# Splitting the weights' low parts on VectorE, with a step order for each engine, in a two-layer stick-breaking and latent-attention step on one Trainium2 core

## The edit

- The low parts of the weights: in layer one DVE writes pieces 0, 2 and 3 of every group, and GpSimd piece 1 after DVE's piece 0. In the second layer's steps DVE writes all four. The groups between the layers, and the first one, stay as they were. DVE also writes the gated pair's low part.
- One order list for each of PE, ScalarE and DVE (GpSimd walks DVE's and takes from it only the powers and its piece), and a fourth for step -1.
- The scores of both heads of one block are issued one behind the other (letter D), into two banks, from the two halves of the partitions. The sample's scores are one product with a block-diagonal `qs`.
- The masks leave PE: the scan's second operation is now a maximum with a bfloat16 table (`seen`, `seen_s`) that is 1 where a key is not seen, in place of a bypass.
- `qkr` goes: the scaled q and k are written into `qkn` and multiplied there in place. On SP a step is now: piece 0 of the next load, the outputs, the cache, then pieces 1 to 3 (before: the load, the cache, the outputs).

```diff
+PE_A = [("C", 0), ("S", 0), ("C", 1), ("D", 0), ("X", 0), ("C", 2), ("X", 1), ("T", 0), ("D", 1), ("T", 1), ("O", 0),
+        ("C", 3), ("T", 2), ("M", 0), ("D", 2), ("O", 1), ("T", 3), ("X", 2), ("T", 4), ("D", 3), ("X", 3), ("G", 0),
+        ("X", 4), ("T", 5), ("T", 6), ("O", 2), ("Z", 0), ("T", 7), ("T", 8), ("O", 3), ("G", 1), ("O", 4)]
+ACT_A = [("W", 0), ("C", 0), ("W", 1), ("S", 0), ("C", 1), ("X", 0), ("W", 2), ("D", 0), ("T", 0), ("X", 1), ("C", 2),
+         ("D", 1), ("T", 1), ("T", 2), ("C", 3), ("M", 0), ("D", 2), ("X", 2), ("T", 3), ("X", 3), ("D", 3), ("T", 4),
+         ("G", 0), ("X", 4), ("T", 5), ("T", 6), ("T", 7), ("T", 8), ("G", 1), ("Z", 0), ("H", 0), ("W", 3)]
+DVE_A = [("C", 0), ("N", 0), ("C", 1), ("S", 0), ("N", 1), ("D", 0), ("O", 0), ("C", 2), ("W", 0), ("D", 1), ("C", 3),
+         ("N", 2), ("M", 0), ("N", 3), ("O", 1), ("D", 2), ("D", 3), ("O", 2), ("G", 0), ("O", 3), ("W", 1), ("V", 0),
+         ("W", 2), ("O", 4), ("G", 1), ("H", 0), ("W", 3)]
...
+            def score_a(p, par, k):
+
+                i = NT - 1 - k
+                pe.wait_ge(s_stay, UA * p + 2 * k + 1)
+                for h in range(2):
+                    u = 1 + 2 * k + h
+                    r = slice(h * HD, (h + 1) * HD)
+                    pe.matmul(SCR[(par + u) % 2][:, 0:(i + 1) * P], qkt[r, par, 0, i * P:(i + 1) * P],
+                              qkt[r, par, 1, 0:(i + 1) * P], start=True, stop=True).then_inc(s_score, 1)
...
             def rms_a(q, par, c):
                 sl = c % 2
                 pool.wait_ge(s_mean, NT * q + c + 1)
+                if begun(CA * q + c - 1):
+                    pool.wait_ge(s_dve_c, CA * q + c - 1)
...
+                    elif (what, n) == ("W", 1):
+                        if not (isinstance(p, int) and p < 0):
                             sem, count = last_reader(p + 2)
                             pool.wait_ge(sem, count)
-                        split_piece(p + 2, n, par, KD * 512)
-                    elif (what, n) == ("O", OA - 1) and att:
-                        out_lo(p)
+                        pool.wait_ge(s_lo, PIECES * (p + 2) + 1)
+                        split_piece(p + 2, 1, par, KD * 512)
...
+            def split_piece(g, j, slot, cols):
+
+                n = cols // PIECES
+                c = slice(j * n, (j + 1) * n)
+                dve.wait_ge(s_hi, PIECES * g + j + 1)
+                v.tensor_tensor(wlo[slot][:, c], raw[:, c], whi[slot][:, c].bitcast(F32),
+                                ALU.subtract).then_inc(s_lo, 1)
...
-                v.tensor_tensor_scan(out=left[0:r, ub, SEQ - n:SEQ][:, ::-1], data0=back, data1=back, initial=1.0,
-                                     op0=ALU.mult, op1=ALU.bypass).then_inc(s_left, 1)
+                mask = seen_s[0:r, :] if u == 0 else seen[:, SEQ - n:SEQ]
+                v.tensor_tensor_scan(out=left[0:r, ub, SEQ - n:SEQ][:, ::-1], data0=back, data1=mask[:, ::-1],
+                                     initial=1.0, op0=ALU.mult, op1=ALU.max).then_inc(s_left, 1)
...
             def step_d(p, par, att=True, ahead=True):
                 for what, n in order_d(p):
-                    if what in "QK" and ahead:
+                    if what == "W":
+                        g = p + G_D + 2
+                        if n == 0:
+                            sem, count = last_reader_d(p)
+                            dve.wait_ge(sem, count)
+                        split_piece(g, n, g % 2, COLS[g])
+                    elif what in "QK" and ahead:
```

More of the change, by code:

```diff
@@ L119 @@
           ("F", 5), ("T", 8), ("E", 6), ("F", 6), ("O", 2)]
-MX = sum(w == "X" for w, _ in STEP_A[:STEP_A.index(("M", 0))])
+MX = sum(w == "X" for w, _ in PE_A[:PE_A.index(("M", 0))])
 AHEAD = {"C", "M", "G", "X", "Z", "Q", "K", "Y", "N"}
@@ L193, in build @@
         g_col = keep("g_col", [P, 3, KD])
+        o_rope = at[0]
         o_rope = at[0]
@@ L445, in _, with load_group @@
         def _(sp):
-            def load_group(g, piece):
-                for j in range(PIECES):
+            def load_group(g, piece, js=range(PIECES)):
+                for j in js:
                     if not isinstance(g, int) or g:
@@ L548, in step @@
                 if isinstance(p, int) and p + 3 >= NP:
-                    load_late(p + 3)
+                    load_late(p + 3, [0])
                 else:
-                    load_pair(p + 3)
+                    load_pair(p + 3, [0])
+                if not last:
+                    outputs(p + 1, 1 - par)
                 if not (isinstance(p, int) and (p + 2 >= NP or p < 0)):
@@ L554, in step @@
                     cache_pair(p + 2, par)
-                if not last:
-                    outputs(p + 1, 1 - par)
+                if isinstance(p, int) and p + 3 >= NP:
+                    load_late(p + 3, [1, 2, 3])
+                else:
+                    load_pair(p + 3, [1, 2, 3])
             step(-1, 1)
@@ new lines, in score_s @@
+            def score_s(p, par):
+                if begun(UA * p - 1):
+                    pe.wait_ge(s_stay, UA * p - 1)
+                pe.wait_ge(s_xev, XA * (p + 1))
+                pe.matmul(SCR[par][0:2 * SMP, 0:SKEY], qs[:, par, :], kct[:, par, :],
+                          start=True, stop=True).then_inc(s_score, 1)
+            def score_a(p, par, k):
[6 more added lines that the diff above has]
+                              qkt[r, par, 1, 0:(i + 1) * P], start=True, stop=True).then_inc(s_score, 1)
@@ L775, in step_a @@
             def step_a(p, par, att=True, ahead=True):
-                for what, n in STEP_A:
+                for what, n in PE_A if att else START_A:
                     if what in AHEAD:
@@ L794, in step_a @@
                         if what == "S":
+                            score_s(p, par)
+                        elif what == "D":
                             score_a(p, par, n)
@@ L1303, in step_a @@
             def step_a(p, par, att=True, ahead=True):
-                for what, n in STEP_A:
+                for what, n in ACT_A if att else START_A:
                     if what in AHEAD:
@@ L1901, in step_a @@
             def step_a(p, par, att=True, ahead=True):
-                for what, n in STEP_A:
+                for what, n in DVE_A if att else START_A:
                     if what == "C" and ahead:
@@ L1908, in step_a @@
                         sums_a(p + 1, 1 - par, n)
+                    elif what == "N" and ahead:
                         scale_a(p + 1, 1 - par, n)
@@ L1913, in step_a @@
                         sample_sums(p + 2)
+                    elif what == "V" and ahead and not (isinstance(p, int) and p + 2 >= NP):
                         sample_norm(p + 2, par)
@@ L1916, in step_a @@
                         gate_a(p + 1, 1 - par, n)
+                    elif what == "W":
+                        if n == 0 and not (isinstance(p, int) and p < 0):
+                            sem, count = last_reader(p + 2)
+                            dve.wait_ge(sem, count)
+                        if n != 1:
+                            if n == 2:
+                                dve.wait_ge(s_lo, PIECES * (p + 2) + 2)
+                            split_piece(p + 2, n, par, KD * 512)
+                    elif what == "H" and att:
+                        out_lo(p)
                     elif what == "S" and att:
-                        weight_a(p, par, n)
+                        weight_a(p, par, 0)
+                    elif what == "D" and att:
+                        weight_a(p, par, 1 + 2 * n)
+                        weight_a(p, par, 2 + 2 * n)
                     elif what == "O" and att:
@@ L1922, in _ @@
             step_a(-1, 1, att=False)
+            dve.wait_ge(s_masks, 6)
             step_a(0, 0)
```

132 lines of the change are left out of this document (56 added, 76 removed), and 3 rows, old and new, of the table STEP_A.

## The program it belongs to

```python
def sb_attend(q, k, v, t0):
    z = einsum('bqhd,bkhd->bhqk', q, k) * (SB_HEAD_DIM ** -0.5)
    mask = tk[None, :] < tq[:, None]
    log_stay = where(mask, log_sigmoid(-z), 0.0)
    after = lax.cumsum(log_stay, axis=3, reverse=True) - log_stay
    w = where(mask, exp(log_sigmoid(z) + after), 0.0)
    return einsum('bhqk,bkhd->bqhd', w, v)
# layer: h = rms_norm(x); q, k, v, gate = split(h @ w_in, 4); q, k = rms_norm per head
# x = x + (silu(gate) * o) @ w_o ; new k and v are outputs
```

## Baseline

| what | value |
|---|---|
| three runs | 852.27, 853.41, 854.46 us (median 853.41) |
| the profiled execution's own time | 852.24 us |
| its span, first to last instruction | 850.4 us |
| granted clock of TensorE, mean over the span | 0.966 |
| weights and other input read | 50.88 MB |

### One profiled run, no edit

How to read it: one execution, slowest core, us unless ns; L and a number is a source line. 1 busy time by engine, 2 the same in 40 slices (tenths; PEclk the granted TensorE clock), 3 DMA queues, 4 the chain that set the end, 5 groups by cost and what they waited for, 6 DMA issues and landing times.

```text
span 850.4 us, 13744 instructions
## 1 busy us (share of the span) xinstructions
PE 798.2 (94%) x4807; PEld 643.6 (76%) x4807; DVE 445.3 (52%) x1032; ACT 332.6 (39%) x848; POOL 310.3 (36%) x262
## 2 busy tenths in 40 slices
PE   5889999999899999889999889999999999999996
PEld 4777887778787878656878878999777777765785
DVE  5647475766566675672145442115755555556322
ACT  7534342433333333341168343323344343446211
POOL 4546161525252443441123454434434232433100
PEclk9999999989998999869999999999999999999999
DMA  7541304040404040314022242221102002020211
GB/s 198 136 126 43 91 18 116 1 133 0 131 0 131 1 132 25 102 47 155 15 93 91 92 155 86 85 91 32 57 22 62 5 27 74 26 93 6 106 50 57
DMA packets 68283, 61.84 MB, mean 73 GB/s; under 512 B 7336, under 2 KB 55232, under 8 KB 68224
## 3 DMA queue, kind: packets, MB, share of 16 engines
q1 hardware_dynamic: 68224, 61.07, 23.2%
HBM read 50.88 MB, written 10.17 MB: 72 GB/s over the span
## 4 chain that ended last, share of the span: by engine, by line
PE 69%; issue 10%; DVE 10%; POOL 5%; ACT 3%; SPq 2%; DMA 1%; POOLq 0%; DVEq 0%; ACTq 0%
PE bank L436 14%; PE bank L438 13%; PE bank L437 13%; PE bank L735 3%; DVE left L1881 3%; PE bank L1036 3%; POOL rstd L1632 2%; PE bank L1080 2%; PE bank L1082 2%; PE bank L1081 2%; PE bank L747 2%; PE bank L771 2%; PE bank L1064 2%; DVE wgt L1886 2%; PE bank L1034 2%
## 5 line engine op out<-in xcount | busy, mean ns | idle before, releaser
L1567 POOL TENSOR_TENSOR wlo<-raw,whi 128x1024 fp32r<-128x1024 f32 (+3 forms) x80 | 192.0, 2408 | 129.4 <-ACT whi L1166 129.2
L436 PE MATMUL bank<-whi,hthi 128*128 128x384 f32 (+1 forms) x296 | 105.3, 356 | 1.8 <-DVE qkr L1836 1.5
L437 PE MATMUL bank<-wlo,hthi 128*128 128x384 f32 (+1 forms) x296 | 102.3, 346 | 0.0
L438 PE MATMUL bank<-whi,htlo 128*128 128x384 f32 (+1 forms) x296 | 102.3, 346 | 0.0
L1166 ACT ACTIVATE whi<-raw 128x1024 fp32r<-128x1024 f32 (+3 forms) x84 | 82.4, 1005 | 32.4 <-PE bank L438 31.0
L1881 DVE TENSOR_TENSOR_SCAN left<-stay 128x512 f32<-128x512 f32 (+4 forms) x72 | 76.5, 1062 | 18.9 <-ACT stay L1274 18.4
L436 PE MATMUL bank<-hthi,whi 128*128 128x272 f32 x256 | 78.0, 305 | 0.0
L437 PE MATMUL bank<-htlo,whi 128*128 128x272 f32 x256 | 76.1, 297 | 0.0
L438 PE MATMUL bank<-hthi,wlo 128*128 128x272 f32 x256 | 76.1, 297 | 0.0
L1735 POOL TENSOR_TENSOR rstd<-msq,neg_half 128x2 f32<-128x2 f32 (+1 forms) x44 | 36.9, 839 | 97.5 <-DVE msq L2054 97.1
L1886 DVE TENSOR_TENSOR wgt<-left 128x512 f32<-128x512 f32 (+4 forms) x72 | 65.7, 912 | 2.8
(11 more groups left out here) (210 smaller groups left out, 1678.3 us busy)
## 6 DMA issues: line engine op xcount, KB each, us to landing
raw<-in_w_in_a SPq DMA_DIRECT2D x64, 256.0 KB, 4.1
raw<-in_w_in_b SPq DMA_DIRECT2D x24, 256.0 KB, 3.1
raw<-in_w_o_a SPq DMA_DIRECT2D x16, 256.0 KB, 3.5
raw<-in_w_kv_b SPq DMA_DIRECT2D x16, 256.0 KB, 3.1
raw<-in_w_o_b SPq DMA_DIRECT2D x16, 256.0 KB, 2.8
raw<-in_w_q_b SPq DMA_DIRECT2D x16, 192.0 KB, 2.4
x_in<-in_x_prompt SPq DMA_DIRECT2D x4, 512.0 KB, 5.2
out<-qkn SPq DMA_DIRECT2D x8, 256.0 KB, 3.6
```

Source lines behind the costliest of these rows:

```text
L436: eng.matmul(dst, st[0], mv[0], start=(k == 0), stop=False)
L437: eng.matmul(dst, st[0], mv[1], start=False, stop=False)
L438: mm = eng.matmul(dst, st[1], mv[0], start=False, stop=(k == n - 1))
L1567: nc.gpsimd.tensor_tensor(wlo[slot][:, c], raw[:, c], whi[slot][:, c].bitcast(F32), ALU.subtract).then_inc(s_lo, 1)
```

## Timing with the edit

New time over old: 0.974, so faster.

The changed kernel took **830.40 us** (median of 4 runs, 829.23 to 831.66) beside 852.84 us for the kernel before: ratio 0.974, 95% interval 0.971 to 0.977. Faster, as forecast, and inside the range; but 22.4 us were gained where 42 were forecast. The profiled execution took 829.59 us, 827.8 of them span.

What follows compares the result with a forecast made beforehand. PE was taken to bound the kernel, losing time to waits for VectorE, which GpSimd stops, and to the lower clock behind them. 852.2 - 42 (seven steps) - 2 (step -1) + 2 (step 7) = 810 us; range 795 to 835.

Steps and rivals of the forecast that it cites:

- Masks and pairs: PE in a full step: masks save 0.6 us, sample's scores 0.1, paired scores 2.2, so 40.5 becomes 37.6 us.
- the ratio 0.62 of the products O: Paired scores on PE: overlap taken from the two heads' alternating products O, so 5.84 us becomes 3.6.
- both heads at once: Rival for the score pairs: a pair costs one head, PE saves 0.7 us more a step; 805 us, chance 0.13.
- Low parts and scan: VectorE in layer one: 1.21 us per low part; scan of 512 with the table unchanged at 1.21 us.
- VectorE did not become the bound: Rival: the scan with maximum takes twice as long, VectorE needs 47 us a step; 870 us, chance 0.04.
- The lists: Full step's engine orders: today's waits go; new waits 0.5 us at units 5 and 6, 0.45 in chunk 0; 38.5 us.
- the walk: One full step followed through the order lists with measured durations; GpSimd's piece starts near 26.5 us, behind the sample's power.
- the end of the step waits, and the clock falls with it: Rival: chain reached 2 us late, PE stands 2.5 us every chunk 0, clock 0.92 to 0.96; 838 us, chance 0.12.
- Step 7: Layer one's last step: the 3.6 us chain lies open, less blocking gives back 1 to 2; 2 us more (0 to 4).
- Step -1: Step before step 0: VectorE no longer blocked, M ahead of X 2 and X 3; 2 us less (0 to 4).
- The second layer: Four pieces of a pair move to VectorE; PE busy 159.2 of 161.1 us, so 0, 3 us either way.

Runs made afterwards that it cites:

- The fastest version: Changed kernel plus three edits (GpSimd's piece later, second layer's low parts on GpSimd, last piece before last gate), then layer one's GpSimd piece moved to VectorE: 797.53 us.
- the serial pair: Changed kernel with a product of zeros between the two heads' scores of a block, so the heads run one behind the other: 844.13 us, ratio 0.991.

## Looking back

### Why the prediction was right, and where it was not

*What bounded the kernel* was right: VectorE, stopped by GpSimd, made PE wait, and the clock fell behind the waits. Three of four pieces moved to VectorE are worth 27 us on the changed order (the run with all low parts on GpSimd), about half of it by the stops, and the last piece 4 us more.

*Masks and pairs.* PE's work was put at 37.6 us a step and is 36.9 (the version without GpSimd's piece, where PE is never idle in a step). The term at fault is the pair: I took the ratio 0.62 of the products O, and the measured one is 1.06 of 2.1, one half, with which the forecast's own sum comes to 36.9. The rival "both heads at once" had the mechanism right. "TensorE: Matmul & The Clock Gate" of the Trainium skill, Part 3, says that matmuls on different row groups run at the same time; the trace agrees, 1.06 us for two heads as for one. The products O were the wrong yardstick: their heads divide the output, not the rows.

*Low parts and scan.* 1.21 us for a piece was forecast, 1.22 and 1.23 measured; a scan of 512 takes 1.22 us with the table, 1.21 without. VectorE did not become the bound.

*The lists: the step that failed.* I wrote that GpSimd's piece "holds VectorE for up to 2.4 us just before units 5 and 6", 0.5 us for PE, and that X 2 and X 3 "have 1 to 2 us of slack". The piece does start behind the sample's power, 27.0 us into step 3 where the walk said 26.5, but the scaling of chunk 3 stands on VectorE right behind the sums which that power waits for. So VectorE meets GpSimd there and not at units 5 and 6, and X 3, with no slack, waits 1.6 to 1.9 us. In four steps a stretch at the low clock follows, 1.5 us. 36.9 + 1.9 + 1.5 + 0.4 for chunk 0 is 40.7. I had the right collision at the wrong instruction: the walk gave start times to 1 us, and the two operations start 0.35 us apart.

The rival "the end of the step waits, and the clock falls with it" had this mechanism, a wait with the clock behind it, in the wrong place: the end of the step costs 0.4 us, as forecast (0.45). Its sum has a slip: 42.6 us a step leaves out the 0.5 at units 5 and 6; with it the step is 43.0 and the rival's time 842 us, not 838.

*Step 7* lost 4.3 us, not 2. The open chain was seen and sized rightly (3.79 us of waiting, 3.6 forecast). What the sum put at nothing is the 3.27 us before the pair D 0, which came with the pairs and ScalarE's own list: the walk was made for a full step, where chunks 0 and 1 cover W 0 and W 1. The other waits are 3.8 us where all of them were 3.6, and PE's shorter work gave 2.6 back (17.9 us busy for 20.5, though the clock there is 0.59 for 0.70). The fastest version still waits 2.3 us before D 0. Step -1 gave 1.3 us of the 2.

*The second layer* was put at 0, 3 either way, and lost 7. I argued from shares: PE busy for 159 of 161 us, VectorE for 90. But VectorE works in strict order, and the place of a piece decided: ahead of a scaling that PE wants at once, 1.1 us became 0.5 to 1.1 us of waiting, seven times, 5.4 in all, and behind the last of them stands a stretch at the low clock. The share showed that VectorE had time, not that it had it there.

The sum of the misses, by the starts of chunk 0 and of the output projection before and after: steps 0 to 5 gave 26.8 us where 36 were forecast (9.2 short), steps 6 and 7 together 1.9 where 4 were (2.1), step -1 1.3 where 2 were (0.7), and what follows layer one took 7.4 where 0 was. That is 19.4 us, the difference between 42 and the 22.6 by which the span fell.

### What to carry to other kernels

An engine's free share says that work fits, not where: for each moved piece, look up the instruction that comes next in that engine's order and who waits for it. Where two engines exclude each other, look for the places where both become ready on the same signal; those collide in every round, and a little piece kept "to share the load" can cost both more than it is worth (25.1 against 24.1 us of VectorE). Price a saving on an engine that also waits twice: to undo the pairs cost 14 us while waits hid a part of it, and 24 once the waits were gone (some 5 of either are the added products). And walk the first and the last round by themselves: an order that is covered in a full step can lie open there, as ScalarE's did in step 7.

### What was not expected of the hardware

A piece of GpSimd that starts after an operation of VectorE can still stop it. At 200.64 the scaling of chunk 3 was issued, beside the sample's power; the piece that started 0.35 us later held it until 203.6 (2.97 us). In the run with all low parts on GpSimd the same operation, again issued 0.35 us ahead, waited through two pieces in a row: 5.27 us for an operation of 0.42. The power is not what holds it. Without a piece behind it, in the version without GpSimd's piece, VectorE and GpSimd show

```profile
190.61 0.43 DVE L1870 TENSOR_TENSOR qkn<-qkn,g_qk 128x256 f32<-128x256 f32 x1
```

```profile
190.30 0.69 POOL L1658 TENSOR_TENSOR rstd_s<-msq_s,neg_half 64x2 f32<-64x2 f32 x1 [0.73 <-DVE msq_s L1885]
```

"SBUF — State Buffer" of the Trainium skill, "Who interferes with whom", says that issue order decides who blocks. Where GpSimd stood idle before its piece the trace agrees: with the piece behind the scaling, a scan issued at 195.28 took its usual 0.68 us, and the piece that started at 195.38 took 2.77 us instead of 2.34. At 200.64, by the recorded starts, it does not. Nor is VectorE always kept out between two pieces: in step 6 of the run with all low parts on GpSimd the same scaling was issued inside the first of two, and came through ahead of the second's end:

```profile
345.43 2.10 DVE L1869 TENSOR_TENSOR qkn<-qkn,g_qk 128x256 f32<-128x256 f32 x1
```

```profile
344.91 4.89 POOL L1584 TENSOR_TENSOR wlo<-raw,whi 128x1024 fp32r<-128x1024 f32 x2
```

What decides it behind a power stays open, also because the profile gives GpSimd's spans as rough.

The low clock follows the waits only in part. Waits of 1.6 to 1.9 us before X 3 were followed by it in steps 1 to 4 and not in steps 0, 5 and 6 of the same run, and not in step 2 of the run with the last piece ahead of the last gate. In the kernel before, the waits of steps 0 to 6 were followed by it, as the prediction says of today's waits, but not a wait of 1.43 us at 453.2, between the layers. Step -1 has a wait of 1.9 us near 34 us in all nine traces with the change: a low stretch stands behind it in five of them. And the serial pair's steps 0 and 5 have a low stretch without any wait of PE over 0.25 us in them. In the four traces without the wait before X 3 steps 0 to 6 have none, so here its removal took the low clock away; what else decides stays open, and a step read from one trace can be off by what such a stretch costs (1.5 us for G 0 in step 3).
